# ScalarE's SiLU of one chunk pair, issued after both scalings of the next pair instead of between them

## What was changed

In ScalarE's list the SiLU of pair jc-1 stood behind the scaling of the first half (br 0) of pair jc. It now stands behind the scaling of the second half (br 1). The last SiLU of the stage stays where it was. No other engine's list changes, and no operation is added or removed.

```diff
                     if tok[0] == "up" and tok[3] == 7:
                         jc, br = tok[1], tok[2]
                         convolve(i, jc, br)
-                        if br == 0 and jc > 0:
+                        if br == 1 and jc > 0:
                             silu(i, jc - 1)
                     elif tok == ("down", 0, 0, 0):
                         silu(i, NFC - 1)
```

## The program it belongs to

```python
D_MODEL, SEQ, D_FF, CONV_W = 1024, 4096, 2816, 3

def conv_ffn(h, w_up, conv_w, conv_b, w_down):
    L = h.shape[1]
    a = h @ w_up                                     # (L, 2 * D_FF)
    ap = jnp.pad(a, ((0, 0), (CONV_W - 1, 0), (0, 0)))
    c = ap[:, 0:L] * conv_w[0]
    for k in range(1, CONV_W):
        c = c + ap[:, k:k + L] * conv_w[k]
    c = c + conv_b
    gate, up = jnp.split(c, 2, axis=-1)
    return (jax.nn.silu(gate) * up) @ w_down
```

## The kernel as it stood

| | us |
|---|---|
| three runs | 2549.72, 2836.04, 2850.26 (median 2836.04) |
| the profiled execution, its own time | 2571.09 |
| its span on the slowest core | 2569.2 (eight cores: 2527.7 to 2569.2) |
| TensorE matmul busy | 2251.0 (88%) |
| VectorE busy | 1674.5 (65%) |
| ScalarE busy | 1311.1 (51%) |
| GpSimd busy | 549.2 (21%) |
| chain of waits, shares of the span | TensorE 65%, VectorE 12%, DMA 10%, issue 6%, ScalarE 5%, GpSimd 2% |

### One profiled run, no edit

The page is one execution under the profiler, slowest core; times in us unless marked ns, Lnnn a source line. Parts: engine busy times, 40 slices in busy tenths (PEclk is TensorE's granted clock), DMA queues, the critical chain, the costliest instruction groups (busy, mean ns, idle before and its releaser), DMA issues.

```text
span 2569.2 us, 39233 instructions; the slowest of 8 cores (2527.7 to 2569.2 us)
## 1 busy us (share of the span) xinstructions
PE 2251.0 (88%) x11008; PEld 1019.0 (40%) x11008; DVE 1674.5 (65%) x2149; ACT 1311.1 (51%) x2018; POOL 549.2 (21%) x889
## 2 busy tenths in 40 slices
PE   2679887787699898999899898998989989899796
PEld 1234343333244444444344443444434444344342
DVE  6756577656686677677766676556754667424784
ACT  1432553225463556526673467825578446786150
POOL 3101361113411042112311142011420113100141
PEclk9779998899999999999999999999999999999898
DMA  8846697648947354564366353573535645254542
GB/s 193 211 89 172 104 183 160 194 136 182 249 146 227 120 182 134 162 210 135 128 167 221 126 177 100 159 238 115 185 91 160 207 138 177 72 133 129 182 152 80
DMA packets 133466, 406.14 MB, mean 158 GB/s; under 512 B 15708, under 2 KB 23132, under 8 KB 133228
## 3 DMA queue, kind: packets, MB, share of 16 engines
q1 hardware_dynamic: 97280, 280.01, 35.6%
q0 software_dynamic: 32352, 116.08, 19.5%
q10 hardware_dynamic: 3632, 7.56, 1.0%
HBM read 369.45 MB, written 75.76 MB: 173 GB/s over the span
## 4 chain that ended last, share of the span: by engine, by line
PE 65%; DVE 12%; DMA 10%; issue 6%; ACT 5%; POOL 2%; ACTq 0%; DVEq 0%; SPq 0%; POOLq 0%
PE ps L368 20%; PE ps L615 10%; PE ps L631 10%; PE ps L521 9%; PE ps L542 9%; DMA sb_wslot<-wts 6%; PE ps L588 4%; DVE sb_cc L1120 3%; DVE sb_cc L1123 3%; ACT sb_cc L827 2%; DMA sb_wslot<-wtb 2%; DVE sb_cn L1048 1%; DMA wtb<-sb_wslot 1%; PE ps L380 1%; POOL sb_cc L1302 1%
## 5 line engine op out<-in xcount | busy, mean ns | idle before, releaser
L787 ACT ACTIVATE sb_pt<-ps 128x1024 bf16<-128x1024 f32 x576 | 575.2, 1001 | 217.3 <-PE ps L521 207.2
L615 PE MATMUL ps<-sb_hTh,sb_wslot 128*128 128x512 bf16 x2816 | 626.1, 383 | 32.3 <-DMA sb_wslot<-wts 23.2
L631 PE MATMUL ps<-sb_wslot,sb_arena 128*128 128x512 bf16 x1408 | 496.3, 386 | 26.3 <-DMA sb_wslot<-wts 18.6
L368 PE MATMUL ps<-sb_hTx,sb_wslot 128*128 128x512 bf16 (+1 forms) x1664 | 408.6, 396 | 49.1 <-DMA sb_wslot<-wtb 26.2
L615 PEld LDWEIGHTS ps<-sb_hTh,sb_wslot 128*128 128x128 bf16 x2816 | 275.4, 99 | 373.9 <-issue 58.8
L1120 DVE SCALAR_TENSOR_TENSOR sb_cc<-ps,sb_consts,sb_cc 128x511 f32<-128x511 f32 x352 | 262.8, 746 | 172.3 <-ACT sb_cc L827 168.2
L521 PE MATMUL ps<-sb_qa,sb_kslot 96*128 96x512 bf16 x896 | 308.4, 389 | 14.6 <-ACT sb_pt L787 14.5
L1048 DVE RECIPROCAL sb_cn<-ps 64x512 f32<-64x512 f32 x64 | 215.0, 3359 | 155.7 <-PE ps L542 153.9
L542 PE MATMUL ps<-sb_pt,sb_kslot 128*128 128x512 bf16 x896 | 299.8, 381 | 0.0
L1123 DVE SCALAR_TENSOR_TENSOR sb_cc<-ps,sb_consts,sb_cc 128x510 f32<-128x510 f32 x352 | 263.5, 749 | 39.4 <-DVE sb_cc L1120 3.6
L827 ACT ACTIVATE sb_cc<-ps,sb_consts 128x512 f32<-128x512 f32 x352 | 267.8, 777 | 37.6 <-PE ps L615 37.2
(11 more groups left out here) (157 smaller groups left out, 2275.7 us busy)
## 6 DMA issues: line engine op xcount, KB each, us to landing
sb_wslot<-wtb SPq DMA_DIRECT2D x356, 512.0 KB, 4.1
sb_wslot<-wts POOLq DMA_DIRECT2D x76, 512.0 KB, 13.5
wtb<-sb_wslot SPq DMA_DIRECT2D x54, 512.0 KB, 10.0
sb_kslot<-kvv SPq DMA_DIRECT2D x96, 256.0 KB, 5.0
sb_kslot<-kvk SPq DMA_DIRECT2D x96, 192.0 KB, 3.9
out<-sb_htm POOLq DMA_DIRECT2D x32, 512.0 KB, 5.5
res<-sb_xr POOLq DMA_DIRECT2D x28, 512.0 KB, 4.4
sb_htm<-res POOLq DMA_DIRECT2D x28, 512.0 KB, 7.1
```

The costliest lines, as they stand in the source:

```text
L368: ins = pe.matmul(ps[b][0:lhsT(i).shape[1], 0:Tt], lhsT=lhsT(i), rhs=rhs(i), start=i == 0, stop=i == n - 1)
L615: ins = pe.matmul(ps[b][:, :], lhsT=wu[:, kc * 256 + br * 128:kc * 256 + (br + 1) * 128], rhs=hTh[:, kc * T:(kc + 1) * T], start=kc == 0, ...
L631: ins = pe.matmul(ps[b][:, :], lhsT=arena[:, kc * T + s * 128:kc * T + (s + 1) * 128], rhs=wd[kc // 4][:, (kc % 4) * 512:(kc % 4 + 1) * 51 ...
L787: act.activation(out=pt[k % NP][:, 0:W], in_=ps2[1 + k % 2][:, 0:W], func=AF.Exp, scale=ATTN_SCALE).then_inc(*S.up("act_exped", ("p", j, k)))
```

## Measured

Faster: a run takes 1.1% less time than it did.

| | before | after |
|---|---|---|
| runs, us | 2549.72, 2550.96, 2555.83, 2568.16, 2667.28, 2836.04, 2850.26 | 2522.43, 2524.34, 2526.21, 2531.13, 2533.29, 2537.49, 2832.6 |
| median of all, us | 2568.16 | 2531.13 |
| ratio | | 0.9886, 95% interval 0.986 to 0.9912 |
| profiled span, slowest core | 2569.2 | 2520.5 |
| all cores' spans | 2527.7 to 2569.2 | 2501.5 to 2520.5 |

The ratio leaves out the runs of over 2600 us, in which the cores of one die ran at a lower clock, whatever the kernel. Before's four others have a mean of 2556 us, and 1.14% of that is 29 us (22 to 36 by the interval).

What follows compares the result with a forecast made beforehand. Elementwise engines in a ring, slower than TensorE, bound the up-projection; 25 us of waits plus 9 of clock make 34: 2549.7 - 34 = 2516 us. Within 2%: 0.82; faster by over 2%: 0.15; slower: 0.03.

Steps and rivals of the forecast that it cites:

- a ring: Steady up-projection: VectorE, GpSimd's hand-over, ScalarE's SiLU and scaling behind it form a circle, 3.63 us a pair against TensorE's 3.47.
- The lag collects over the stage: Up-projection's lag shows behind it: scores wait 30.4 us for VectorE, last down-projection 5.3; the change leaves one pair's latency.
- 25 us of waits returned: Behind the up-projections: about 9 of the scores' 30.4 us stay, and some 4 of the product wait's 5.3 return.
- The waits for the exponentials stay: Score matmuls behind the up-projections: their waits for the exponentials were to remain; no size given.
- 9 us from the clock: TensorE behind the score waits: shorter waits may return about half of some 18 us lost to the low clock.
- 4 us a boundary: Behind each up-projection: half of the 8 to 9 us in which TensorE works is lost at the lower clock.
- sum of 34 us: Whole kernel: total time returned by waits and clock, nearly all on TensorE's path, 1.3% less.
- The way to slower that was feared: Up-projection: later SiLU and product stretch their ring from 2.9 to 3.9 us a pair, about 2597 us; slower: 0.03.

## Looking back

### Why the prediction was right in its sum and wrong in two of its terms

**The main cause.** The kernel is faster by 1.14% (about 29 us, forecast 1.3%) because the change opens a ring. Before, ScalarE's SiLU of a pair waited 1.21 us for VectorE's second half and GpSimd's hand-over, and the next second half's scaling stood behind it; VectorE idled 0.51 us for that scaling, and a pair took 3.63 us where TensorE needs 3.46. The lag was paid behind each up-projection. Now a pair takes 3.46 us, and the score matmuls wait 11.8 us in place of 30.4 for VectorE. Two kinds of run show it from both sides. With the ring lengthened by 0.34 us on GpSimd and the old order kept, a pair took 3.97 us and the kernel 2.15% more; the same in the new order left the wait for VectorE at 11.7 us. And with the old order kept but the gate half's hand-over added early, so that the SiLU waits for the first half alone, the wait was 11.9 us and the kernel at 0.9842 of before.

**The lag collects over the stage: right.** The forecast was that a small difference in each of 22 pairs makes the wait, and not the last pair. 22 times 0.17 us is 3.7 us, and at the five steady boundaries the scores' wait fell by 3.3 to 4.6 us each. The new order in the last pair alone left 26.9 us of the 30.4; the old order in the last pair alone cost 0.8 us.

**25 us of waits returned: near.** The scores' wait fell by 18.6 us instead of 21 (1.73 us stay at a steady boundary, not 1 to 1.5), and the last down-projection's wait for the product by 3.4 of the 4 forecast: 22.0 us.

**"The waits for the exponentials stay": wrong.** They rose from 15.2 to 22.0 us, by 6.5 at the five steady boundaries. Of these, 6.0 us are time that the upper clock saved in the score matmuls just ahead of the wait. The end of that wait hangs on ScalarE: the last SiLU, the table load of 1.28 us and the exponential's own 1.0 us. It came forward nearly as far as the first score did, 17.9 us against 18.4. Only the sum of both waits and of the matmuls between them is a gain: 49.5 us before and 31.6 after over the five boundaries.

**9 us from the clock: wrong in place and size.** The forecast took half the working time at the lower level as lost, some 18 us in all, and half of that as returned. (The 18 don't follow from its own 4 us a boundary: five steady boundaries make 20, all seven 28.) The granted clock did rise, from 0.74 to 0.83 over 20 us. But most of the work that it sped up lies between the two waits, and those 6.0 us went into the wait for the exponentials. Behind that wait TensorE still works at the lower level: 4.2 us instead of 5.4 at the end of the fourth up-projection, worth 0.6 us, and some 1.1 us over the five boundaries. Only in the last period, where no exponential follows, did the clock come back wholly: 0.83 over the 20 us from 2509, and 1.00 from 2463 after. There the 71 matmuls behind the wait for the product took 15.49 us instead of 17.82, 2.3 us less. So the clock gave back about 3.4 us, not 9. Multiplying the low stretch by one half prices work that a second wait hides. By the Trainium skill ("TensorE: Matmul & The Clock Gate", section "What's actually happening") the default state of the clock is throttled and activity releases it; the trace agrees in that at the fourth boundary the level is the lower one behind a wait of 5.01 us before and of 3.12 us after, and rises as TensorE works on.

**What the prediction left out.** The same SiLU also held up the second pair, just ahead of the query and key projections. They waited 5.8 us for a bank in five places and 3.8 us more for VectorE. All of it went, here and with the new order in the second pair alone: 9.6 us of waits, and 7 us of the mean span in the runs with the second pair alone. It stood in the view of TensorE's waits of before, thirteen lines under the scores' wait.

So it is partly chance that the sum of 34 us lies near the 29 measured. By the two traces the terms are 22.0 us of waits instead of 25, less 0.5 at the exponentials, 3.4 of the clock's 9, and a place of 9.6 us not seen. These make 34.5 us for the two profiled cores; what keeps the time of the slowest core from falling by all of it is not shown, and the interval of 22 to 36 us holds both.

**The way to slower that was feared** was the product, one scaling later, holding up the scaling two pairs on. It did not happen: the ring over SiLU and product fits into TensorE's pair, as 3.46 us a pair shows, and ScalarE waited only 12.7 us for a product in the whole run, in 14 places.

### What to carry to other kernels

In a list with a fixed order an operation that waits also delays everything behind it. If the chain of waits shows the same engines in turn, each with its idle bracket, add up one turn and compare it with the bottleneck's: a few tenths of a microsecond a turn (0.17 here) hardly show in the stage and come all at once at the first place that needs the last result. The ring can be cut in either of two ways, by moving the waiting operation back or by letting it wait for less. Here the second also shortened the tail of the stage (the wait for the exponentials was 13.7 us with it and 22.0 with the first), though the times of the two, 0.9842 and 0.9886 of before, are not far enough apart to tell them from each other. When you price a removed wait, follow the next wait behind it: what is saved ahead of that counts only as far as it moves that one's end.

### What the runs showed of the hardware

GpSimd's hand-over of 128x4 takes 0.20 us in the stage and 1.16 in the last pair, where VectorE has just begun its four normalization operations (L913; ScalarE and TensorE follow below, timeline after):

```profile
1835.46 6.00 DVE L913 SCALAR_TENSOR_TENSOR sb_htm<-sb_htm,sb_stat,sb_lnbc 128x1024 f32<-128x1024 f32 x4
...
1835.75 1.16 POOL L1302 TENSOR_TENSOR sb_cc<-sb_cc,sb_hadd 128x4 f32<-128x4 f32 x1
...
1837.05 0.63 ACT L835 ACTIVATE sb_cc<-sb_cc 128x512 f32<-128x512 f32 x1 [2.70 <-POOL sb_cc L1302]
1837.70 1.28 ACT L787 ACT_TABLE_LOAD   x1
...
1839.00 1.94 ACT L787 ACTIVATE sb_pt<-ps 128x1024 bf16<-128x1024 f32 x2
...
1840.27 0.58 PE L521 MATMUL ps<-sb_qa,sb_kslot 96*128 96x512 bf16 x1 [3.33 <-ACT sb_pt L787]
```

The taps on VectorE read one operand from PSUM, and beside them the hand-over is short; L913 reads two large ones from SBUF. The first of the four lasts 1.38 us, from 1835.46 to 1836.84, and the hand-over ends at 1836.91, 0.07 us later. At the fourth boundary of the kernel before it is the same: L913 ends at 1256.14 and the hand-over, 1.05 us long, at 1256.21. The other way round, the L913 operation that began at 1837.96, while GpSimd's product ran (1837.83 to 1839.16), lasted 2.28 us in place of 1.27. The Trainium skill ("SBUF — State Buffer", section "SBUF: two separate sides") says that GpSimd and a VectorE operation with two SBUF inputs share a port pair under an exclusive lock, the loser blocked for the whole instruction. The trace agrees with it here, in that whichever began second ended late. That about 1 us of the hand-over stands on the path to the exponentials at every boundary; with two hand-over operations in a row it stood there twice, and the wait for the exponentials reached 4.5 us. No run moved the normalization operations themselves, so that the lock is the cause is read from these durations and from the page, and not tested.
